# Two runs of 32 rows per core instead of one run of 64, in a block of recurrence, attention and MLP

## The diff under test

A core now owns 32 rows of the first half of the sequence and the 32 rows 256 further on. In the window (again pushed to the right) the early run is columns 224 to 255 and the late run 480 to 511, so the early rows meet the first 256 columns of the window alone. What follows from that:

- `scores` 0 and 1 are the late rows of heads 0 to 3 and 4 to 7, over 512 keys; `scores` 2 and 3 the early rows, over 256 keys. Maximum, exponential, scaling, turning and splitting go over 256 columns for those two.
- `mix` multiplies key tiles 2 and 3 with the 256 late columns alone, tile 0 with late and early columns in two products of 256, tile 1 with 512.
- The split `u` lies in `uT` itself, at the key tile's own columns; so tiles 2 and 3 can be overwritten after `scores` 1, since the early scores read only tiles 0 and 1. POOL takes tile 3, ACT and DVE take 2, 0, 1.
- `pc` 0 stands between `wk` 1 and `wk` 2, `pc` 1 between `wk` 3 and `scores` 1, and the stream of weights has them there; buffers 10 and 11 are given out after `pc` 2.
- `own` is two copies of 32 columns of each channel block, one from each of the first two turned tiles, so the second window tile to be loaded is now tile 1, not 0.
- `fox_q` and the copies of `mix` have runs of 32 rows; the table of heads and the mask are built for them.

```diff
-SLOTS += four("wmv") + four("wk") + four("pc") + four("wv") + four("pb") + four("wo")
+SLOTS += four("wmv") + four("wk")[:2] + four("pc")[:1] + four("wk")[2:] + four("pc")[1:] + four("wv") + four("pb") + four("wo")
...
+S_AT = (EARLY, EARLY + P, 0, P)
+S_KEYS = (T, T, EARLY, EARLY)
+S_AFTER_WK = (4, 8, 8, 8)
...
-X_TILE = (3, 0, 1, 2)
+X_TILE = (3, 1, 0, 2)
...
                 elif name == "u_hl" and i == NT - 1:
 
-                    pool.wait_ge(fs_done, 4)
-                    link(G.tensor_copy(u_hl[:, 0, i], u[:, i]))
+                    pool.wait_ge(fs_done, 2)
+                    link(G.tensor_copy(split_rows(0, i), natural(i)))
...
-                    act.wait_ge(fs_done, 4)
-                    A(u_hl[:, 0, i], u[:, i], ACT.Copy).then_inc(u_hl_hi, 1)
+                    act.wait_ge(fs_done, 2 if i == 2 else 4)
+                    A(split_rows(0, i), natural(i), ACT.Copy).then_inc(u_hl_hi, 1)
...
-                    dve.wait_ge(turned, 1)
-                    V.tensor_copy(own[:], turned_bank(0)[:, :, P - OWN:P]).then_inc(own_ready, 1)
+                    dve.wait_ge(turned, i + 1)
+                    c = RUN if i == 0 else 0
+                    V.tensor_copy(own[:, :, c:c + RUN], turned_bank(i)[:, :, P - RUN:P]).then_inc(own_ready, 1)
...
-                    pe.wait_ge(fox_q_lo, 2 * i + 2)
-                    dst = ps[:, S_BANK[i]]
+                    pe.wait_ge(fox_q_lo, S_AFTER_WK[i])
+                    dst, keys, c = ps[:, S_BANK[i], 0:S_KEYS[i]], slice(0, S_KEYS[i]), slice(S_AT[i], S_AT[i] + P)
                     for k in range(KD):
-                        product(dst, lambda w: fox_q[:, w, k, i * P:(i + 1) * P], lambda w: uT[:, w, k], k == 0, False)
+                        product(dst, lambda w: fox_q[:, w, k, c], lambda w: uT[:, w, k, keys], k == 0, False)
...
-                    if i == 0:
-                        pe.wait_ge(ft_lo, 4)
...
-                    for j in range(NT):
-                        if i == 0:
-                            pe.wait_ge(*((u_hl_lo, j + 1) if j < NT - 1 else (u_hl_lo_pool, 1)))
-                        ins = product(ps[:, 4 + i % 4], lambda w: u_hl[:, w, j, i * P:(i + 1) * P], lambda w: fox_pT[:, w, j],
-                                      j == 0, j == NT - 1)
+                    late, early, both = slice(EARLY, T), slice(0, EARLY), slice(0, T)
+                    for j, columns in ((2, late), (3, late), (0, late), (0, early), (1, both)):
+                        if i == 0 and j == 2:
+                            pe.wait_ge(ft_lo, 2)
+                            pe.wait_ge(u_hl_lo, 1)
+                        elif i == 0 and j == 3:
+                            pe.wait_ge(u_hl_lo_pool, 1)
+                        elif i == 0:
+                            pe.wait_ge(ft_lo, 4)
+                            pe.wait_ge(u_hl_lo, j + 2)
+                        ins = product(ps[:, 4 + i % 4, columns], lambda w: uT[:, w, i, j * P:(j + 1) * P],
+                                      lambda w: fox_pT[:, w, j, columns], j == 2, j == 1)
```

More of the change, by code:

```diff
@@ L33 @@
 OWN = T // NCORES
+RUN = OWN // 2
+EARLY = T // 2
 NT = T // P
@@ L118 @@
 LRU_RING = 4
-STEPS = [("norm", 0), ("gain", 0), ("norm", 1), ("turn", 0), ("own", 0), ("norm", 2), ("turn", 1), ("high_low", 0), ("norm", 3)]
+STEPS = [("norm", 0), ("gain", 0), ("norm", 1), ("turn", 0), ("own", 0), ("norm", 2), ("turn", 1), ("own", 1), ("high_low", 0), ("norm", 3)]
 STEPS += [("turn", 2), ("high_low", 1), ("turn", 3), ("split", 0), ("q", 0), ("high_low", 2), ("high_low", 3), ("params", 0), ("split", 1)]
@@ L135 @@
 STEPS += [("branch", "pa"), ("gate", "gb"), ("mask", 0), ("mem_mix", 0), ("mem_mix", 1), ("wmv", 0), ("mem_mix", 2), ("wmv", 1), ("mem_mix", 3), ("wmv", 2)]
[L136 to L139, removed]
+STEPS += [("decay", 0), ("wmv", 3), ("nat", "yc"), ("wk", 0), ("nat_turn", "yc"), ("wk", 1), ("pc", 0), ("wk", 2), ("scores", 0)]
+STEPS += [("wk", 3), ("pc", 1), ("scores", 1), ("u_hl", 3), ("u_hl", 2), ("scores", 2), ("scores", 3), ("u_hl", 0)]
+STEPS += [("prob_turn", 0), ("prob_turn", 1), ("u_hl", 1), ("pc", 2), ("prob_turn", 2), ("prob_turn", 3), ("pc", 3)]
 STEPS += [("mix", 0), ("mix", 1), ("branch", "pc")] + [("mix", k) for k in range(2, KD)]
@@ L786, in scan @@
                 s = b % LRU_RING
-                starts = lru_a[s][:].rearrange("p (c n) -> p c n", n=OWN)[:, :, 0]
+                starts = lru_a[s][:, 0:EARLY].rearrange("p (c n) -> p c n", n=RUN)[:, :, 0]
                 link(V.tensor_tensor(starts, starts, keep[:], ALU.mult))
@@ L905, in _ @@
                     link(V.tensor_copy(head_of_r[:], head_of[:]))
-                    link(V.tensor_copy(c_rows[OWN:P, T - OWN:T], causal[OWN:P]))
+                    for half in range(2):
+                        r, c = slice(OWN + half * RUN, OWN + (half + 1) * RUN), (half + 1) * EARLY
+                        link(V.tensor_copy(c_rows[r, c - RUN:c], causal[r, half * RUN:(half + 1) * RUN]))
                 elif name == "tri":
@@ L1285 @@
     for core in range(NCORES):
-        end = (core + 1) * OWN
+        end = EARLY + (core + 1) * RUN
+        mine = np.concatenate([x[end - EARLY - RUN:end - EARLY], x[end - RUN:end]])
         window = np.zeros((T, D), np.float32)
@@ L1293 @@
         before[NCORES - core:] = 1
-        in_maps.append({**same, "x_win": window.reshape(NT, P, D), "x_own": np.concatenate(np.split(x[end - OWN:end], 2, axis=1)),
+        in_maps.append({**same, "x_win": window.reshape(NT, P, D), "x_own": np.concatenate(np.split(mine, 2, axis=1)),
                         "params": np.concatenate(table + [valid.reshape(NT, P).T, np.tile(before, (P, 1))], axis=1),
@@ L1298 @@
     r = run_bass_kernel_spmd(nc, in_maps, core_ids=list(range(NCORES)))
-    return np.concatenate([np.concatenate(np.split(r.results[core]["y"], 2), axis=1) for core in range(NCORES)])[None]
+    rows = [np.concatenate(np.split(r.results[core]["y"], 2), axis=1) for core in range(NCORES)]
+    return np.concatenate([y[half * RUN:(half + 1) * RUN] for half in range(2) for y in rows])[None]
```

77 lines of the change are left out of this document (47 added, 30 removed).

## The computation

```python
u = rms_norm(h, g_pre); z = u @ w_in                         # 512 x 8200
y_a = rg_lru(causal_depthwise_conv(z[:, lru]), ...)          # recurrence over the rows
q, k, v = z[:, q], z[:, k], z[:, v]                          # 8 heads of 128 channels
c = cumsum(log_sigmoid(z[:, f] + b_f))                       # a forgetting factor per head and row
logits = q @ k.T * 128 ** -0.5 + c[rows] - c[keys]
logits = where(key <= row, logits, -inf)                     # causal
y_b = softmax(logits) @ v
y_c = memory_attention(z[:, mq], rms_norm(mem) @ w_mem_kv)   # 256 memory rows, 4 heads
merged = sigmoid(ga) * (y_a @ w_pa) + sigmoid(gb) * (y_b @ w_pb) + sigmoid(gc) * (y_c @ w_pc)
h = h + rms_norm(merged @ w_o, g_post)
out = h + rms_norm(square(relu(rms_norm(h) @ w_up)) @ w_down)
```

## The kernel as it stood

| | |
|---|---|
| time, median of 3 runs | 337.28 us (337.12 to 337.96) |
| the profiled execution | 337.88 us; slowest core's span 336.3 us |
| spans of the 8 cores | 331.9 to 336.3 us |
| TensorE busy, slowest core | 313.9 us, 93% of the span |
| DVE, ACT, POOL busy | 114.9, 104.9, 33.8 us |
| HBM read | 98.94 MB, 295 GB/s over the span |

### One profiled run, no edit

The page is one execution under the profiler, slowest core; times in us unless marked ns, Lnnn a source line. Parts: engine busy times, 40 slices in busy tenths (PEclk is TensorE's granted clock), DMA queues, the critical chain, the costliest instruction groups (busy, mean ns, idle before and its releaser), DMA issues.

```text
span 336.3 us, 5225 instructions; the slowest of 8 cores (331.9 to 336.3 us)
## 1 busy us (share of the span) xinstructions
PE 313.9 (93%) x1948; PEld 178.8 (53%) x1948; DVE 114.9 (34%) x202; ACT 104.9 (31%) x167; POOL 33.8 (10%) x52
## 2 busy tenths in 40 slices
PE   2599999999999999999899999999798999999993
PEld 0455664565446466666788846888236333333331
DVE  0852565764761746351533172211103000000001
ACT  4732438928555491321322061100023000000001
POOL 2023000203003047050000040000000000000000
PEclk9969999999999999999999999999979988888887
DMA  6999999999968699999999969929999999999950
GB/s 183 323 330 339 295 282 356 348 334 344 338 200 247 186 306 322 344 336 285 328 351 337 323 186 287 333 88 279 301 344 354 335 352 341 341 354 339 347 187 33
DMA packets 15404, 99.53 MB, mean 296 GB/s; under 512 B 1866, under 2 KB 1994, under 8 KB 4500
## 3 DMA queue, kind: packets, MB, share of 16 engines
q1 hardware_dynamic: 13680, 94.12, 85.1%
q0 software_dynamic: 832, 2.38, 2.7%
q10 hardware_dynamic: 868, 2.71, 2.4%
HBM read 98.94 MB, written 0.26 MB: 295 GB/s over the span
## 4 chain that ended last, share of the span: by engine, by line
PE 84%; DVE 7%; issue 4%; ACT 2%; DMA 1%; DVEq 0%; ACTq 0%
PE ps L947 36%; PE ps L937 11%; PE ps L938 10%; PE ps L939 10%; PE ps L954 4%; PE ps L1165 3%; PE ps L1015 2%; PE ps L1137 2%; PE ps L988 2%; PE ps L976 1%; DMA u<-x_win 1%; PE ps L1074 1%; DVE u L696 1%; DVE fox_pT L688 1%; ACT ps L527 1%
## 5 line engine op out<-in xcount | busy, mean ns | idle before, releaser
L947 PE MATMUL ps<-raw,own 128*64 128x512 f32 x160 | 38.8, 623 | 0.0
L947 PE MATMUL ps<-raw,hidden 128*64 128x512 f32 x128 | 34.4, 700 | 0.0
L947 PE MATMUL ps<-raw,u2T 128*64 128x512 f32 x128 | 33.5, 684 | 0.0
L776 DVE SCALAR_TENSOR_TENSOR xc<-ps,params,xc 128x511 f32<-128x511 f32 (+2 forms) x24 | 17.9, 748 | 30.6 <-ACT xc L590 28.9
L937 PE MATMUL ps<-uT,lru_hi 128*128 128x512 f32 x64 | 26.0, 406 | 0.0
L938 PE MATMUL ps<-uT,lru_hi 128*128 128x512 f32 x64 | 25.0, 390 | 0.0
L939 PE MATMUL ps<-uT,lru_lo 128*128 128x512 f32 x64 | 25.0, 390 | 0.0
L947 PEld LDWEIGHTS ps<-raw,own 128*64 128x64 f32 x160 | 10.6, 140 | 23.1 <-issue 23.1
L947 PEld LDWEIGHTS ps<-raw,hidden 128*64 128x64 f32 x128 | 10.3, 157 | 22.1 <-issue 22.1
L947 PEld LDWEIGHTS ps<-raw,u2T 128*64 128x64 f32 x128 | 10.0, 153 | 20.7 <-issue 20.5
L450 POOL TENSOR_TENSOR lru_x<-lru_x,lru_t 128x512 f32<-128x512 f32 x8 | 10.1, 1290 | 80.6 <-ACT lru_t L640 80.6
(11 more groups left out here) (210 smaller groups left out, 496.2 us busy)
## 6 DMA issues: line engine op xcount, KB each, us to landing
raw<-stream SPq DMA_DIRECT2D x84, 1024.0 KB, 19.3
lru_raw<-lru_w ACTq DMA_DIRECT2D x5, 512.0 KB, 9.8
u<-x_win SPq DMA_DIRECT2D x4, 512.0 KB, 7.3
lru_raw<-lru_w SPq DMA_DIRECT2D x3, 512.0 KB, 16.3
wri_raw<-w_ri SPq DMA_DIRECT2D x1, 1024.0 KB, 20.8
mem_in<-mem SPq DMA_DIRECT2D x2, 512.0 KB, 39.3
gate<-b_gate POOLq DMA_DIRECT2D x6, 128.0 KB, 17.0
g_mem_all<-g_mem POOLq DMA_DIRECT2D x1, 512.0 KB, 12.1
```

The lines of the kernel that those rows point to most:

```text
L776: ins = V.scalar_tensor_tensor(out=xc[b % 2][:, s:T], in0=ps[:, 4 + b % 2, 0:T - s], scalar=cols[:, CW + CONV_W - 1 - s, b:b + 1], in1=xc[ ...
L947: ins = mm(ps[h * OWN:(h + 1) * OWN, bank], rows_k[:, kk], raw[BUFFER[n]][:, c:c + HALF], start=first and kk == 0, stop=last and kk == 1)
```

## Expected

TensorE (84% of the span) and the transfers were taken to bound the kernel side by side. Terms of -10.6 + 1.5 + 0.2 + 0.2 = -8.7 us took 337.9 to 329.2, less 0.6 for the median: 328.6 us, range 325.5 to 331.5.

## On the chip

Run time went down by 2.7%.

The changed kernel took **328.2 us** (median of 4 runs, 327.4 to 328.9), the kernel before 337.2 us beside it on the same chip: a ratio of 0.973, 95% interval 0.970 to 0.976. Forecast were 328.6 us and a range of 325.5 to 331.5. The profiled execution took 328.3 us; its slowest core, core 7, has a span of 326.4 us, and the eight spans lie between 324.5 and 326.4 us.

A forecast was written before the change was run, and what follows sets the result against it.

The forecast's parts named there:

- The price of a product: Scores 2 and 3 and mix: 0.227 us at 512 columns, 0.120 at 256; saves 5.3 and 4.8 us.
- The estimate from the Trainium skill: Rival that weight loading binds 256-column products: by that page 0.17 us each, 335.8 us in all; rival's chance 0.04.
- The stalls ahead of the mix: TensorE waits 1.0 and 1.3 us in the first mix step for low parts; 2.3 against 0.7, 1.5 us more.
- The chain of the two short tiles: DVE's softmax work on the two 256-key score tiles ahead of the mix: 2.2 us each, 4.4 together.
- The wait for `wk` 3: Low parts through 2.0 us after wk 3's matmuls, covered by a pc slot of 1.9: up to 0.2 us.
- Short runs in `fox_q` and the mix: Copies in shorter runs: taken as costing nothing; at worst twice their time, 1.3 us on the wk 3 wait.
- The loads come forward with TensorE: Load behind the mix issued at 217.4 us, last load about 8.7 us earlier; rival, no earlier: 336.3 us, chance 0.05.
- Transfers without idle time up to the end of the mix: From 192 us to the mix's end: of 10.4 us of idle transfers nearly 9 are used up.
- A gap after the mix: Sign of being wrong: the loads leave a gap after the mix; no size given.
- The clock falls at the same place: Clock 1.00 ends soon after up slots begin, same program place; rival, same time: 327.6 us, down to 326, chance 0.13.
- The half clock: Rival: the two new waits ahead of the mix could dip the clock, some 2.1 us; 330.3 to 332, chance 0.15.
- Of the sum, -8.7 us at the end of the mix: At the mix's end: -10.6 + 1.5 + 0.2 + 0.2 = -8.7 us, with nothing given back or gained later.

The follow-up runs named there:

- three wide kernels: Changed kernel with 512-column products again in scores 2 and 3 (332.0, 333.8 us), in the mix (332.8, 333.6 us), or in both (338.6, 338.1, 337.3 us).
- kernel with held loads: Changed kernel, but the three loads behind the mix wait for the end of the last wv slot: 336.3 us, against 328.8 us unedited on the same chip.
- kernel with the early load and the filling: Changed kernel with one load issued after half of a reordered mix, and unused matmuls in TensorE's waits for the merged rows: 328.7 us, ratio to before 0.972.
- reordered kernel: Changed kernel with scores 0 moved behind wk 3 and pc 1 moved behind the first two prob_turns: 328.4 us, ratio to before 0.976.
- kernel with all edits: Changed kernel with pc 1 before wk 3, later u splits, mix 1 begun early, filled merged-row waits, one load after half the mix: 327.3 us, ratio 0.968.

## Looking back

### Why the prediction was right, and where its steps missed

- **The price of a product.** Held: 0.120 us at 256 columns, scores 2 in 3.0 us, mix 17.4 where 17.0 was worked out. The three wide kernels show that this is the gain, up to the 0.4 us gained or 1.8 us lost that the last of them leaves open. The estimate from the Trainium skill ("TensorE: Matmul & The Clock Gate", Back-to-back issue gap), 0.17 us, and the 335.8 us by it, are refuted by 0.120: at this shape the distance is nearly in proportion to the columns.
- **The stalls ahead of the mix.** The places and the mechanism held, the size did not: 0.58 + 0.85 = 1.43 us instead of 2.3, so 0.8 more than before, not 1.5. The second tile was laid out rightly (its scaling took 1.72 us beside POOL). Counted from the end of scores 1 at 185.9 us, the late probabilities were through after 12.0 us instead of 12.6, all of them after 198.95 + 0.75 - 185.9 = 13.8 instead of 14.7; TensorE arrived after 11.7, where 11.6 was forecast. The chain of the two short tiles was put too long: they took 3.95 us instead of 4.4.
- **The wait for `wk` 3.** Mis-sized the other way: 0.40 instead of up to 0.2 us. The price taken from `wk` 2 held: the low parts were through 178.66 + 1.28 - (175.88 + 2.08) = 1.98 us after the matmuls of `wk` 3, behind the softmax of scores 0 as in the kernel before. The cover was put too long: `pc` 1 starts before the recorded end of `wk` 3 and ends 1.73 us after it, not 1.9, and TensorE starts 0.15 us after the last low part.
- **Short runs in `fox_q` and the mix.** Nothing, as taken: 690 and 692 ns on DVE, 596 and 598 on ACT, as with long runs.
- **The loads come forward with TensorE.** Held, and the kernel with held loads shows that it was needed: 7.6 of 8.0 us. The load behind the mix went out at 217.0 us on core 0 (217.4 forecast), and the last one landed 8.0 us earlier there.
- **Transfers without idle time up to the end of the mix.** This step failed. They stand still around the end of the mix: of the 40 us from 192 to 232 us a share of 0.10 on core 7 and 0.13 on core 0 is idle, 4.0 and 5.2 us, not the 10.4 - 9 = 1.4 us that were left in the forecast. A gap after the mix was one of the prediction's own signs of being wrong, and it is there. The queue is nearly empty before the load behind the mix is issued, and from that issue to its first bytes another 1.0 to 2.4 us pass, which the forecast put at nothing. It cost nothing in the sum, because all loads behind the mix count from their own issue; the kernel with the early load and the filling, which closes the gap (idle share 0.01 to 0.04), takes the time of the changed kernel. SP's wait was 14.6 us on core 7 and 15.3 on core 0, not 18: between the splitting of `u` and that load SP issues four others, the last of them at 201.1 us on core 0.
- **The clock falls at the same place.** Held: on a mean over the cores 0.81 begins 6.0 us after the first `up` slot before, 5.6 after; that slot came 9.0 us earlier and the fall 9.3.
- **The half clock.** It was put down to waits of TensorE, as a risk for the new ones; behind the new waits no core shows it. It stayed where it was, behind the merged rows. The cores do not share alike: on core 0, which had it before and not after, the gain is 336.3 - 325.1 = 11.2 us; on core 7, where it is the other way round, 332.9 - 326.4 = 6.5. The slowest core has it in both profiles, so that the forecast from slowest to slowest was not touched; that it was not off by the 1.7 us that 3.4 us at half clock cost is luck.

Of the sum, -8.7 us at the end of the mix was forecast; measured are 9.1 on core 0 and 9.7 as a mean. The smaller stalls ahead of the mix are 0.7 of this 1.0, a shorter stall without a dependency in `wk` 1 is 0.3 (1.32 us as a mean before, 1.04 after) and a stretch at half clock behind that stall, on core 3 of the kernel before, is 0.2; the longer wait for `wk` 3 takes 0.2 back. At the first `up` slot only 9.0 us of the 9.7 are left, since five cores instead of two lose 1.7 us each behind the merged rows (3 x 1.7 / 8 = 0.6). That the time came within 0.4 us of the forecast is thus in part luck: two misses of opposite sign.

### What to carry to other kernels

Price a product by the distance between starts at its own shape, read from a stage that has that shape; it held to 0.001 us across stages here. Where weights are streamed, find the load that waits for the stage to be shortened, and ask whether it comes forward with the stage: if not, the gain is lost. Before a wait of 1 or 2 us is removed by reordering, look what the moved work kept apart.

### What was not expected of the hardware

- TensorE stalls without a dependency where slots of 64-column matmuls follow each other: 0.3 to 2.6 us ahead of the last two matmuls of `wk` 1 in the profiles of all kernels, and again 124 matmuls later (2 + 8 + 114) in the reordered kernel, 123 (2 + 8 + 64 + 8 + 41) in the kernel with all edits. The traces show on what these stalls end. Besides the queues of the loads the page lists one of the kind `instruction` (queue and kind: packets, MB, share), here in the changed kernel, with 16 packets of 16 KB:

```profile
q8 instruction: 16, 0.26, 0.3%
```

All 130 of these stalls that are longer than 0.15 us, in fourteen profiles, end 0.9 to 1.6 us after such a packet has landed: on core 4 of the reordered kernel one moves from 170.72 to 171.75 us, and TensorE goes on at 172.92. In the changed kernel the packet lands 4.3 to 5.5 us ahead of the matmul that stands 124 behind the first stall, and there is no stall. So TensorE waits there for its own instructions, as far as timing can show it; no run changed how they are fetched. The Trainium skill ("Runtime: NRT & Kernel Launch", Instruction fetch mechanics) has the instructions come in blocks of 256, mostly hidden. 124 matmuls with a weight load each are 248 instructions, which fits; with 1.04 to 2.41 us it was not hidden here.
- Half the clock for 3.4 us behind waits of 1.34 and 0.45 us; also behind some of these stalls (core 6 of the changed kernel run again: 0.50 from 167.0 to 170.4 us, behind 2.33 us of standing still). Waits of 0.58 and 0.85 us did not bring it.
- One chip granted 0.81 in stretches from 44 us on, and full clock at times in the last 60 us. There the transfers set the end, so what an edit is worth there need not be what it is worth on a chip where TensorE does.
